# Packing the next tile's mixer stages into the first 106 of 128 expert picks instead of 120

## The edit

`pace` scaled the points so that the last one, `onehot`, lay at pick 120 of the tile; it is now at pick 106, and all other points are scaled by the same factor. In the step whose first 16 picks have already been taken (`z_kept`) only the rest is scaled. The picks behind the last point follow in one run.

```diff
     assert PACE["onehot"] <= PICKS - SLOTS and PACE["2onehot"] <= 2 * PART - SLOTS and PACE["3onehot"] <= 3 * PART - SLOTS, PACE
+
+    MIXED = 106
 
     FIRST_PACE = {"next z0": 4, "next z1": 6, "peerq2": 9, "keys2": 11, "peerq3": 13, "keys3": 14, "first": 16}
     FIRST = FIRST_PACE["first"]
@@ -416,7 +418,7 @@
                     first = FIRST if z_kept else 0
-                    return first + PACE[point] * (PACE["onehot"] - first) // PACE["onehot"]
+                    return first + PACE[point] * (MIXED - first) // PACE["onehot"]
```

## The computation

```python
def reference(x, ...):
    for l in range(DEPTH):                                   # 2
        h = _rmsnorm(x, norm_mix[l])
        z = h @ w_in[l]
        # ... oa: differential attention, ob: latent attention,
        # ... oc: spatial gating, od: dilated attention
        x = x + jnp.concatenate([oa, ob, oc, od], axis=-1) @ w_out[l]
        x = x + _peer(_rmsnorm(x, norm_ffn[l]), peer_w_q[l], peer_sub_keys[l], peer_u[l], peer_v[l])
    return _rmsnorm(x, final_norm)

def _peer(h, w_q, sub_keys, exp_u, exp_v):                   # per chunk xc of 128 tokens
        q = (xc @ w_q).reshape(PEER_CHUNK, PEER_HEADS, 2, half)
        s = jnp.einsum('thce,cne->thcn', q, sub_keys).astype(jnp.float32)
        sv, si = lax.top_k(s, PEER_TOPK)
        # ... cand: all sums of the two halves' scores, cidx: their expert numbers
        top, pos = lax.top_k(cand, PEER_TOPK)
        eidx = jnp.take_along_axis(cidx, pos, axis=-1)
        g = jax.nn.softmax(top, axis=-1)
        a = jax.nn.gelu(jnp.einsum('td,thkd->thk', xc, exp_u[eidx]).astype(jnp.float32))
        return jnp.einsum('thk,thkd->td', (g * a).astype(exp_v.dtype), exp_v[eidx])
```

## The kernel as it stood

| | before |
|---|---|
| median of 3 runs | 1599.74 us (1595.63 to 1599.83) |
| the profiled execution | 1598.18 us, span 1596.4 us |
| PE busy | 1324.3 us (83%) |
| DVE busy | 1003.1 us (63%) |
| POOL busy | 965.8 us (61%) |
| ACT busy | 655.4 us (41%) |
| DMA moved | 609.44 MB, mean 382 GB/s |
| of it the experts' rows (software queue) | 536.94 MB |

### Its profile

The page is one execution under the profiler, slowest core; times in us unless marked ns, Lnnn a source line. Parts: engine busy times, 40 slices in busy tenths (PEclk is TensorE's granted clock), DMA queues, the critical chain, the costliest instruction groups (busy, mean ns, idle before and its releaser), DMA issues. The chain is left out here.

```text
span 1596.4 us, 15565 instructions
## 1 busy us (share of the span) xinstructions
PE 1324.3 (83%) x3892; PEld 643.9 (40%) x3892; DVE 1003.1 (63%) x2765; ACT 655.4 (41%) x2061; POOL 965.8 (61%) x1032
## 2 busy tenths in 40 slices
PE   7886988799886987998797896889989777777776
PEld 5553543354442543443353453445345322222222
DVE  1564477758664876668564766746758688446544
ACT  3522344654342435554333433445534343334332
POOL 0007577566664675676665675557766677777772
PEclk9898999899998998999999999899999999999999
DMA  9129999999999999999999999999999999999997
GB/s 367 43 86 366 379 411 409 409 380 407 410 406 406 383 407 411 409 411 408 409 407 407 377 406 410 405 360 394 408 410 409 409 411 409 409 409 410 409 410 283
DMA packets 177287, 609.44 MB, mean 382 GB/s; under 512 B 18352, under 2 KB 19632, under 8 KB 177200
## 3 DMA queue, kind: packets, MB, share of 16 engines
q0 software_dynamic: 147456, 536.94, 84.9%
q1 hardware_dynamic: 27616, 68.88, 11.3%
q10 hardware_dynamic: 2128, 2.65, 0.5%
HBM read 607.34 MB, written 1.05 MB: 381 GB/s over the span
## 5 line engine op out<-in xcount | busy, mean ns | idle before, releaser
L857 PE MATMUL pe_sum<-rows_uv,diag 128*128 128x512 f32 x2040 | 984.1, 622 | 207.3 <-DMA rows_uv<-in_experts_v,expert 136.5
L1165 DVE SCALAR_TENSOR_TENSOR rows_uv<-rows_uv,h_bank 128x1024 f32<-128x1024 f32 x512 | 608.3, 1219 | 294.8 <-DMA rows_uv<-in_experts_u,expert 272.1
L1581 POOL DMA_INDIRECT rows_uv<-in_experts_u,expert x512 | 483.1, 944 | 382.8 <-DVE rows_uv L1165 129.7
L857 PEld LDWEIGHTS pe_sum<-rows_uv,diag 128*128 128x128 f32 x2040 | 377.2, 196 | 757.4 <-issue 610.3
L1590 POOL DMA_INDIRECT rows_uv<-in_experts_v,expert x512 | 481.6, 941 | 226.5 <-issue 127.7
L557 ACT ACTIVATE gelus<-dots 128x1 f32<-128x1 f32 x512 | 101.1, 197 | 390.5 <-DVE rows_uv L1165 388.2
L568 ACT ACTIVATE diag<-id_sb,weights 128x128 f32<-128x128 f32 x510 | 204.8, 402 | 16.7
L562 ACT ACTIVATE weights<-gelus,gate 128x1 f32<-128x1 f32 x512 | 150.6, 294 | 16.6
L978 PE MATMUL s_bank<-ring,hT 128*128 128x308 f32 x320 | 89.0, 434 | 4.8 <-DMA ring<-in_w_in 4.2
L978 PEld LDWEIGHTS s_bank<-ring,hT 128*128 128x128 f32 x320 | 62.5, 196 | 33.8 <-issue 14.9
L1122 PE MATMUL s_bank<-hT,ring 128*128 128x128 f32 x448 | 54.5, 282 | 14.0 <-DMA ring<-in_w_q 14.0
(11 more groups left out here) (192 smaller groups left out, 883.4 us busy)
## 6 DMA issues: line engine op xcount, KB each, us to landing
ring<-in_w_in SPq DMA_DIRECT2D x20, 1232.0 KB, 13.2
ring<-in_w_q SPq DMA_DIRECT2D x14, 1024.0 KB, 11.7
ring<-in_w_out SPq DMA_DIRECT2D x12, 1024.0 KB, 10.2
rows_uv<-in_experts_u,expert POOLq DMA_INDIRECT x512, 13.1
rows_uv<-in_experts_v,expert POOLq DMA_INDIRECT x512, 13.4
rows_uv<-in_w_in SPq DMA_DIRECT2D x4, 1232.0 KB, 14.2
rows_uv<-in_w_out SPq DMA_DIRECT2D x3, 1024.0 KB, 15.1
z<-in_ffn_gains SPq DMA_DIRECT2D x4, 512.0 KB, 7.0
```

The costliest lines, as they stand in the source:

```text
L857: last = nc.tensor.matmul(pe_sum[c][:, :], diag[:, i % DIAGS, :], rows_uv[:, 1, p % SLOTS, c * CH:(c + 1) * CH], start=(p == 0), stop=(p = ...
L1165: V.scalar_tensor_tensor(rows_uv[:, 0, b, :], rows_uv[:, 0, b, :], 1.0, h2_bank[:, :], ALU.mult, ALU.mult, accum_out=dots[:, p:p + 1]).the ...
L1581: G.indirect_dma_start(rows_uv[:, 0, b, :], None, experts_u, bass.IndirectOffsetOnAxis(ap=expert[:, tile % T, p:p + 1], axis=0)).then_inc( ...
```

## Measured

Change in run time: +0.63%.

| | before | after |
|---|---|---|
| median | 1599.74 us (1595.13 to 1600.99, 5 runs) | 1607.95 us (1606.28 to 1608.6, 5 runs) |
| ratio of the runs, 95% interval | | 1.0063 (1.0051 to 1.0075) |
| span of the profiled execution | 1596.4 us | 1604.5 us |
| DMA moved | 609.44 MB, mean 382 GB/s | 609.44 MB, mean 380 GB/s |

The changed kernel is slower by 0.63% by the ratio, which is taken over the runs; between the medians it is 8.2 us, 0.51%. The page of after: busy times are close to those of before, and so are the bytes.

A forecast was written before the change was run, and what follows sets the result against it. The prediction took the DMA to bound the kernel; at most about 4 us could be won, and one or two new holes of 2 to 3 us against one perhaps closed gave net +2 us: 1602 us, range 1593 to 1613 us.

The forecast's parts named there:

- the DMA bounds the kernel: Wherever the change acts: DMA share near 1.03, about 409 GB/s, also across the tile boundary; time changes only by DMA shortfall.
- at most about 4 us could be won: Sum of the possible gains: the hole at 1040 to 1055 us with its sides, and GpSimd's short waits.
- one hole in the third tile (share 0.86): At 1040 to 1055 us, share 0.86 against 1.03: about 2.5 us to win, some 0.6 us on its sides.
- GpSimd's 4.1 us of waits for expert numbers: What is left of 123.5 us after the start's 119.4 us; little of it was said to reach a full DMA queue.
- the slots in flight absorb most of it: Eight slots cover about 20 us, so most of the some 40 us of slack moved to the tail is absorbed.
- 14 picks: Picks per tile moved from among the mixer's stages to behind them, at about 2.9 us each, some 40 us of slack.
- the number and size of the new holes: Holes like the one at 1040 us: one or two more, 2 to 3 us each, one perhaps closed, net +2 us.
- a time within 0.3% of before: Middle case of the whole kernel's time, chance 0.45, against 0.22 for faster and 0.33 for slower by over 0.3%.
- the waits for rows as slack: VectorE's and TensorE's waits for expert rows, about 43 and 20 us per mixer tile; taking away 40 us uses it up.

## Review

### Why the prediction was right in its direction and what it missed

The main cause of the outcome: the kernel is bound by its DMA, and drawing the mixer's stages together leaves fewer picks between one stage and the next. The engines then wait for each other at the stages while no dot or sum of a pick frees a slot, GpSimd has nothing to fetch into, and the DMA runs dry. Summed over stretches of 2.5 us against the full 409 GB/s, the DMA was short by 18.5 us before and by 28.8 us after; those 10.3 us carry the 8.1 us by which the span grew. It ran dry at four places: one among the first tile's stages (shortfall 0.0 before, 6.5 us after) and the 60 us behind each of the three tile boundaries (2.7, 3.4 and -0.1 us before, 5.3, 6.4 and 2.5 us after). Drawing only the first tile's stages together made the kernel slower by a factor of 1.0038 (1.0023 to 1.0054), with the first of these holes and not the others; drawing only the later ones together by 1.0032 (1.0019 to 1.0045), with the others and not the first. The whole change measured 1.0063 (1.0051 to 1.0075). Drawn to 92 picks instead of 106, the kernel took 1629.96 us, 1.0194 of before.

Point by point:

- The prediction said that the DMA bounds the kernel, across the tile boundaries too, and that the time can change only by what the DMA falls short. This held: bytes, instructions and busy times are nearly unchanged, and in every kernel measured the growth of the span follows that of the shortfall to within about 2 us (for instance 33.7 us of shortfall for 32.7 us of span with the stages drawn to 92).
- It said that at most about 4 us could be won, from one hole in the third tile (share 0.86) and from GpSimd's 4.1 us of waits for expert numbers. The waits vanished and no net time was won by it: an earlier list of experts was worth nothing here, where the DMA had other fetches in its queue. The share in that stretch read 0.93, but the third tile's shortfall was 10.1 us before, 8.9 us after and 12.9 us in another kernel with the same points in that tile as after, so this is within what one trace differs from another. The bound itself was too low: the shortfall of the kernel before was 18.5 us, with holes also in the first tile (5.8 us) and the second (2.9 us), so most of what could be won in principle was left out of the sum.
- It said that moving picks behind the stages takes away slack, that the slots in flight absorb most of it, and that new holes come. The direction was right. 13 picks of 2.9 us in three tiles, by estimate 113 us, went from among the stages to behind them, and 8 us of time were lost, so most was absorbed. It counted 14 picks, as if the last point had been at pick 120, a figure that the title has too; the points add up to 119.
- The term that was mis-sized is the number and size of the new holes: it counted one or two of 2 to 3 us, partly offset, net +2 us, forecast 1602 us and gave a time within 0.3% of before the greatest chance; the time was 1607.95 us, 8.2 us above before. Four holes opened or grew, by 6.5 us in the first tile and by 2.6, 3.0 and 2.6 us behind the boundaries. That the time still came inside the forecast range is due to the range's width; the sum gave a quarter of the loss. Two kinds of place were left out. The first tile's stages begin when 16 picks are already gone, so they have only 90 picks, the fewest of all. And behind each tile boundary only one pick instead of two is released ahead of the norm that opens the next mixer; moving just the three earliest points by one pick, with all else as before, cost 1.0028 (1.0016 to 1.0041).
- It took the waits for rows as slack, by estimate 43 us of VectorE's and 20 us of TensorE's for each of the three tiles with a mixer beside them, and said that taking away 40 us uses it up. The size was about right (50 and 22 us in the trace before), the use was not: the totals rose, 272.1 to 292.2 us and 136.5 to 150.6 us, while the kernel slowed. In the last 60 us ahead of the three tile boundaries, where after the change mostly picks run, VectorE's waits for rows rose from 45.7 to 81.9 us in sum, and waits there do not help a stage that is short of picks; in the rest of these tiles they fell only from 103.8 to 86.1 us. So slack was left in sum while the DMA ran dry. We read from this that what counts is the longest time without a freed slot. At the score stage of differential attention beside the first tile's picks, VectorE waited 3.20 us for TensorE before and 8.72 us after, and behind that wait the DMA share was 1.03 before and 0.82 after. Over nine kernels, the five with this hole are the five in which this wait was 6.70 us or more.
- A later theory, that the loss was simply the one pick missing behind the boundaries, explains a part only. With those three points put back alone the changed kernel took 1607.4 us, ratio 1.0069 (1.0050 to 1.0088), no faster. Putting back all the points of the first 11 picks and drawing the rest tighter gave 1.0048 (1.0030 to 1.0067): the holes behind the boundaries were as before, and the one in the first tile stayed, at 6.8 us.

What makes a wait so costly is that each engine works in order. VectorE's dots stand behind the score stage in its program, and GpSimd's fetch of the next `experts_v` row stands behind its fetch of an `experts_u` row, which waited 4.83 us for a dot. The Trainium skill, page "PSUM — Partial Sum Buffer", section "Engine vs sequencer instructions", says that the queues of ScalarE, VectorE and GpSimd are strictly first in, first out. The trace agrees: no dot ran in the 8.72 us, and the first dots behind it, at 277.04, 280.39 and 284.55 us, waited for no row.

What stays open: why the three earliest points cost 0.28% when moved alone and gave nothing back when put back alone. With them put back the shortfall behind the first two boundaries did fall, from 5.3 to 3.9 and from 6.4 to 4.2 us, but that of the third tile behind its first 60 us rose from 2.5 to 6.8 us, and there two traces with the same points differ by 4.8 us. How much of the first tile's hole is due to TensorE's lower clock behind its wait (below) and how much to the wait itself was not tried apart, nor how the shortfall would change with more slots.

### What to carry to other kernels

Where two streams of work are interleaved by hand and one of them feeds the DMA, do not take the sum of the waits for the slack. Compare the depth of the queue with the longest stretch in which no slot is freed; spread the other stream over all the picks there are. To give more picks to the stages at which two engines hand over to each other suggests itself, but was not tried here. Finishing the second stream early bought nothing in this kernel, whose DMA was already full at the boundary. The loss from packing grows faster than the packing: 13 picks cost 0.63%, 27 picks 1.94%.

### What the runs showed of the hardware

TensorE's clock can add to a wait of TensorE. Behind the 4.84 us in which it waited for `cT`, the granted clock was 0.50, that is 1.2 of 2.4 GHz, and the four matmuls on `uq_sb` took 2.90 us; in the kernel before, behind a wait of 0.74 us, the clock was 1.00 and the same four took 1.53 us. Stretches of after and of before (columns as above):

```profile
258.00:262.50 4.50, 4.47 (x7) 2.23 (x8) 4.50 (x8) 0.49 (x1) 2.69 (x3) 0.50 1.03 409
```
```profile
265.00:267.50 2.50, 2.25 (x7) 1.27 (x8) 2.46 (x5) 0.49 (x1) 1.89 (x3) 1.00 1.03 408
```

So a wait of TensorE made the stage behind it longer as well: here 1.37 us (2.90 - 1.53) on these four, and 0.89 us (1.91 - 1.02) on the two that follow. TensorE came to its picks and the scores later by it, so by estimate up to 2.26 of the 8.72 us for which VectorE stood waiting come from the clock. Over nine kernels, these four matmuls took 1.53 us in the four in which TensorE had waited 0.74 to 2.08 us for `cT`, and 2.60 to 2.90 us in the five in which it had waited 3.33 to 8.84 us.

The DMA held 409 to 410 GB/s for tens of microseconds on end, from HBM into the core's memory, with this one core at work. The Trainium skill, page "DMA: Bandwidth & Descriptors", section "Measured (HBM→SBUF, 128 partitions, SWDGE, issued from GpSimd)", gives 425 GB/s for a transfer of 16 MB with the other core idle; this trace, with gathers of 512 KB, comes near it, at 409. The same page, section "Where 436 GB/s comes from", says that for transfers between HBM and SBUF, the core's memory, the HBM side binds at about 358 GB/s per core; with one core at work this trace shows 409, and the measurement decides. No run here has a second core at work.
